# Memory keys two heads to a PSUM bank, memory values in the other two banks

**Profile.** How to read it: one execution, slowest core, us unless ns; L and a number is a source line. 1 busy time by engine, 2 the same in 40 slices (tenths; PEclk the granted TensorE clock), 3 DMA queues, 4 the chain that set the end, 5 groups by cost and what they waited for, 6 DMA issues and landing times.

```text
span 492.4 us, 6228 instructions; the slowest of 8 cores (482.4 to 492.4 us)
## 1 busy us (share of the span) xinstructions
PE 448.4 (91%) x2218; PEld 374.0 (76%) x2218; DVE 338.8 (69%) x630; ACT 270.2 (55%) x407; POOL 100.5 (20%) x50
## 2 busy tenths in 40 slices
PE   8998899999806999999999996989999989999992
PEld 7886688898604787888888875868889988888872
DVE  3584487370104999999999998473786555578893
ACT  4655575370105656666658466445865444477882
POOL 0000000007000255656565553350000000000000
PEclk9999999999956999999999998999999999999998
DMA  6677561558334489999988969635228554989922
GB/s 193 176 220 246 176 192 30 187 122 152 132 124 176 163 266 300 305 320 296 299 244 279 309 201 289 232 108 212 88 73 223 159 155 143 315 250 305 334 97 85
DMA packets 38498, 100.65 MB, mean 204 GB/s; under 512 B 4400, under 2 KB 8512, under 8 KB 38468
## 3 DMA queue, kind: packets, MB, share of 16 engines
q1 hardware_dynamic: 37748, 98.15, 64.2%
q10 hardware_dynamic: 720, 2.11, 1.2%
HBM read 99.16 MB, written 5.29 MB: 212 GB/s over the span
## 4 chain that ended last, share of the span: by engine, by line
PE 51%; DMA 18%; DVE 15%; ACT 7%; issue 6%; POOL 1%; SPq 0%; ACTq 0%; DVEq 0%; POOLq 0%
PE bank L1238 15%; PE bank L1242 15%; PE bank L1240 15%; DMA w_raw<-w_stream 11%; DVE w_lo L938 7%; ACT w_hi L658 3%; DMA xn_raw<-mem_rows 3%; DMA x_raw<-x_turned 3%; PE bank L1346 2%; DVE W L1037 2%; DMA w_raw_own<-w_stream 2%; PE bank L1394 1%; POOL w_lo L608 1%; PE bank L1382 1%; DVE xsq_sum L945 1%
## 5 line engine op out<-in xcount | busy, mean ns | idle before, releaser
L658 ACT ACTIVATE w_hi<-w_raw 128x512 fp32r<-128x512 f32 (+2 forms) x141 | 111.5, 798 | 109.2 <-DMA w_raw<-w_stream 55.4
L938 DVE TENSOR_TENSOR w_lo<-w_raw,w_hi 128x512 fp32r<-128x512 f32 (+2 forms) x119 | 105.6, 898 | 68.8 <-ACT w_hi L658 68.0
L1238 PE MATMUL bank<-w_hi,hn_hi 128*128 128x512 f32 (+2 forms) x304 | 107.8, 389 | 19.0 <-DVE w_lo L938 18.6
L1240 PE MATMUL bank<-w_lo,hn_hi 128*128 128x512 f32 (+2 forms) x304 | 104.2, 377 | 0.0
L1242 PE MATMUL bank<-w_hi,hn_lo 128*128 128x512 f32 (+2 forms) x304 | 104.2, 377 | 0.0
L1238 PEld LDWEIGHTS bank<-w_hi,hn_hi 128*128 128x128 f32 x304 | 57.9, 192 | 31.8 <-DVE w_lo L938 19.4
L608 POOL TENSOR_TENSOR w_lo<-w_raw,w_hi 128x1024 fp32r<-128x1024 f32 (+1 forms) x22 | 52.0, 2361 | 81.1 <-ACT w_hi L658 60.7
L1240 PEld LDWEIGHTS bank<-w_lo,hn_hi 128*128 128x128 f32 x304 | 58.4, 192 | 11.1 <-issue 1.0
L1242 PEld LDWEIGHTS bank<-w_hi,hn_lo 128*128 128x128 f32 x304 | 58.3, 192 | 10.4
L1238 PE MATMUL bank<-hn_hi,w_hi 128*128 128x512 f32 x128 | 40.5, 393 | 4.3 <-DVE w_lo L938 4.3
L1242 PE MATMUL bank<-hn_hi,w_lo 128*128 128x512 f32 x128 | 40.1, 389 | 0.0
(11 more groups left out here) (193 smaller groups left out, 720.1 us busy)
## 6 DMA issues: line engine op xcount, KB each, us to landing
w_raw<-w_stream SPq DMA_DIRECT2D x57, 512.0 KB, 5.4
w_raw<-w_stream SPq DMA_DIRECT2D x81, 256.0 KB, 4.7
x_raw<-x_turned SPq DMA_DIRECT2D x15, 512.0 KB, 5.6
w_raw_own<-w_stream SPq DMA_DIRECT2D x14, 512.0 KB, 5.3
w_raw_out<-w_stream SPq DMA_DIRECT2D x12, 512.0 KB, 5.8
w_raw_early<-w_stream SPq DMA_DIRECT2D x9, 512.0 KB, 4.9
w_raw_idx<-w_stream SPq DMA_DIRECT2D x5, 512.0 KB, 5.7
xn_raw<-mem_rows ACTq DMA_DIRECT2D x4, 512.0 KB, 5.5
```

The costliest lines, as they stand in the source:

```text
L658: act.activation(w_hi[:, n % NW, 0:w], raw, ACT.Copy).then_inc(s.w_high, 1)
L938: dve.tensor_tensor(dst, raw, hi.bitcast(F32), ALU.subtract).then_inc(s.w_low_dve, 1)
L1238: pe.matmul(d, hi, r, start=start, stop=False)
L1240: pe.matmul(d, hi, r, start=False, stop=False)
```

**Old kernel.**

| what | value |
|---|---|
| median of 3 runs | 493.58 us (492.27 to 494.84) |
| the profiled execution's own time | 494.42 us |
| span of its slowest core | 492.4 us |
| spans of the 8 cores | 482.4 to 492.4 us |
| TensorE matmul busy | 448.4 us, 91% |
| VectorE busy | 338.8 us, 69% |
| ScalarE busy | 270.2 us, 55% |

**Task.**

```python
mkv = rms_norm(mem, g_mem[layer]) @ w_mem_kv[layer]      # 256 x 2048 @ 2048 x 1024
mk, mv = jnp.split(mkv, [C_WIDTH], axis=-1)              # keys, values: 4 heads of 128
oc = memory_cross_attention(cq, mk, mv)
y = jnp.concatenate([oa, ob, oc], axis=-1) * jax.nn.silu(gate)
h = h + y @ w_out[layer]
return rms_norm(h, g_final)
```

**Modification.** The key heads 0 and 1 are summed in the two halves of bank 0, the heads 2 and 3 in those of bank 1; only the first matmul into a bank has the start flag. The values go to banks 2 and 3, and wait for the evictions of B's values from those banks. The keys are evicted as two heads and two, instead of three and one. The output's first two column blocks use banks 0 and 1, the third bank 2, the fourth bank 3.

```diff
 def out_parts(n):
     if n < T_OUT2:
-        return [(n - T_OUT, 0, 2), (n - T_OUT, 512, 3)]
+        return [(n - T_OUT, 0, 0), (n - T_OUT, 512, 1)]
     k, c = (2 * (n - T_OUT2), 1024) if n < T_OUT3 else (2 * (n - T_OUT3), 1536)
-    return [(k, c, c // 512 - 2), (k + 1, c, c // 512 - 2)]
+    return [(k, c, c // 512), (k + 1, c, c // 512)]
-FINAL = [(0, 512, T_OUT2, 2), (512, 1024, T_OUT2, 3), (1024, 1536, T_OUT3, 0), (1536, 1792, TICKS, 1), (1792, 2048, TICKS, 1)]
+FINAL = [(0, 512, T_OUT2, 0), (512, 1024, T_OUT2, 1), (1024, 1536, T_OUT3, 2), (1536, 1792, TICKS, 3), (1792, 2048, TICKS, 3)]
...
-                        act.activation(mv[:, t, :], bank[t], ACT.Copy, scale=rstd[:, NB + t:NB + t + 1]).then_inc(s.mv_ready, 1)
+                        act.activation(mv[:, t, :], bank[2 + t], ACT.Copy, scale=rstd[:, NB + t:NB + t + 1]).then_inc(s.mv_ready, 1)
...
                 if n in (T_MV - 1, T_MV):
-                    for h in range(CH - 1) if n < T_MV else (CH - 1,):
-                        if h < CH - 1:
-                            dve.wait_ge(s.mk_done, h + 1)
+                    for h in (0, 1) if n < T_MV else (2, 3):
+                        if h < 2:
+                            dve.wait_ge(s.mk_done, 1)
                         else:
                             dve.wait_ge(s.w_used, T_MV)
-                        dve.tensor_tensor(mk[:, h, :], bank[h][:, 0:NMEM], rstd_b[:, SEQ:SEQ + NMEM], ALU.mult).then_inc(s.mk_ready, 1)
+                        cols = slice(NMEM * (h % 2), NMEM * (h % 2) + NMEM)
+                        dve.tensor_tensor(mk[:, h, :], bank[h // 2][:, cols], rstd_b[:, SEQ:SEQ + NMEM], ALU.mult).then_inc(s.mk_ready, 1)
...
                 for h in range(CH):
-                    if k == 0:
-                        pe.wait_ge((s.bv_evA, s.bv_evD)[h % 2], 2 + h // 2 + 1)
+                    if k == 0 and h % 2 == 0:
+                        pe.wait_ge((s.bv_evA, s.bv_evD)[h // 2], 3)
                     cols = slice(P * h, P * h + P)
-                    last = three([bank[h][:, 0:NMEM]], w_hi[:, n % NW, cols], w_lo[:, n % NW, cols],
-                                 [memT_hi[:, k, :]], [memT_lo[:, k, :]], k == 0, k == KT - 1)
-                    if k == KT - 1 and h < CH - 1:
+                    dst = bank[h // 2][:, NMEM * (h % 2):NMEM * (h % 2) + NMEM]
+                    hi, lo = w_hi[:, n % NW, cols], w_lo[:, n % NW, cols]
+                    pe.matmul(dst, hi, memT_hi[:, k, :], start=k == 0 and h % 2 == 0, stop=False, skip_group_check=True)
+                    pe.matmul(dst, hi, memT_lo[:, k, :], start=False, stop=False, skip_group_check=True)
+                    last = pe.matmul(dst, lo, memT_hi[:, k, :], start=False, stop=k == KT - 1, skip_group_check=True)
+                    if k == KT - 1 and h == 1:
                         last.then_inc(s.mk_done, 1)
...
                 for t in range(2):
                     if k == 0:
-                        pe.wait_ge(s.mk_ready, t + 1)
+                        pe.wait_ge((s.bv_evA, s.bv_evD)[t], 4)
                     cols = slice(P * t, P * t + P)
-                    last = three([bank[t]], memT_hi[:, k, cols], memT_lo[:, k, cols], [w_hi[:, n % NW, 0:512]],
+                    last = three([bank[2 + t]], memT_hi[:, k, cols], memT_lo[:, k, cols], [w_hi[:, n % NW, 0:512]],
                                  [w_lo[:, n % NW, 0:512]], k == 0, k == KT - 1)
```

**Estimate beforehand.** TensorE was taken to bound the kernel where the change acts. The single term, its 1.6 us wait, came off 493.58 us to give 492.0 us, 0.3% less, within 490.4 to 493.6 us.

**After the run.** The edit hardly moved the run time (-0.39%).

With the change the kernel took 492.51 us at the median of 20 runs, against 494.86 us for the kernel before in 20 runs beside them; some of these runs were disturbed (on one die a lower granted clock and longer spans), and all ratios here leave such runs out: 0.9961, 95% interval 0.9943 to 0.998. That is about 0.4% faster, 1.9 us (0.0039 x 494.86), between 1.0 and 2.8 us by the interval.

A forecast was written before the change was run, and what follows sets the result against it.

The forecast's parts named there:

- The term: Before the first matmul of the memory values: TensorE's wait for the eviction of memory key head 0 goes, 1.6 us.
- the half per cent: Whole kernel's time: within 0.5% of before 0.80, faster by over 0.5% 0.14, slower 0.06.
- The wait was taken to reach the end in full: Output stage: expected to shift whole by 1.6 us, as ScalarE's high halves wait 14.3 us for TensorE.
- Two heads in one bank were feared to issue more slowly: Memory keys, where one head follows another in a bank: 0.16 us per place, 5.1 us in all, 497.1 us; chance 4%.
- One small step: VectorE at the key evictions: two evictions behind the next low half shift one by about 0.36 us, unnoticed by TensorE.
- a mere swap of banks that are free by then: Output stage: its column blocks merely swap banks already free by then; no time was counted for it.

**Why the prediction was right.**

The main cause of the 0.4% is one wait: TensorE stood 1.6 us at the start of the memory values, behind VectorE's eviction of a key head from the bank that they were to use. It is gone with the change, and the stretch from the last eviction of B's values to the end is 1.6 us shorter (126.3 to 124.7 us at the median of the cores). With that wait alone put back into the changed kernel, everything else left as the change has it, the ratio to the kernel before was 0.9994 (0.9964 to 1.0023), and the stretch 126.2 to 126.5 us on the four cores on which no other wait grew. With the old banks kept, and only the evictions moved ahead of the next low half on VectorE, the wait also went, the stretch was 124.5 us and the ratio 0.9971 (0.9945 to 0.9998). So what counts is the wait, and the layout of the sums is only one way to be rid of it.

Point by point:

- The forecast was 0.3% less, 1.6 us, from the length of that wait. Measured was 0.39% (0.2 to 0.57%), and 1.6 us in the stretch. The term was of the right size, and it was read from the one row that named it, the longest of TensorE's waits. That the time itself came out close, 492.0 us forecast and 492.51 us measured, is in part luck: the forecast was counted from 493.58 us, the median of three runs, and over 20 runs that base was 494.86 us. That the gain stayed under the half per cent is not settled by these runs, as the interval reaches 0.57%.
- The wait was taken to reach the end in full, since ScalarE's high halves of the weights waited for TensorE and not for weights. They still do: from the last eviction of B's values to the end they waited 16.1 us for TensorE at the median of the cores, 17.9 us before, and TensorE shows no new wait. From ScalarE's first eviction of the memory values to the end it is 54.45 us in both kernels: the whole output stage came forward as it was. In a kernel in which a 2.0 us wait stood at the start of the output instead, that part grew by 2.1 us on the five cores whose clock stayed up. So the stage doesn't swallow a wait that stands ahead of it.
- Two heads in one bank were feared to issue more slowly, 5.1 us in all. The key matmuls start 0.12 us apart in both kernels, also where one head follows the other in a bank, and with the wait put back the changed kernel takes the time of the one before (ratio 0.9994).
- One small step was wrong. VectorE makes the low halves of the weights between the key evictions, and one of them was to come 0.36 us later. Measured from the first key eviction, the first low half came 0.34 us earlier (2.13 us before, 404.42 - 402.63 = 1.79 us after), since one eviction fewer now stands ahead of it, and the next one at the same distance (3.26 us in both). Counted from TensorE's first value matmul, which no longer waits for VectorE, that next one came 1.85 us later than before (4.55 us behind it in place of 2.70). TensorE's wait for a low half was 0.2 us in both kernels.
- The swap of the output's banks was called a mere swap of banks that are free by then. It costs nothing, but the gain depends on it: with the values in banks 2 and 3 and the output's first two blocks still there, TensorE waited 2.0 us for ScalarE's evictions of the values, and the ratio to the kernel before was 1.003 (0.9992 to 1.0067), no gain left.

**What to carry to other kernels.**

An in-order engine that releases a bank late may be late for a reason of its own: here VectorE waited for a weight half that TensorE didn't need for three more tiles, and the eviction stood behind it. Look for two ways out, another bank or another place in the queue; both gave the same here. When banks are moved, follow the chain to the next stage that uses them, or the wait moves along.

**What the runs showed of the hardware.**

How much a wait of TensorE costs depended on the clock behind it, which had not been expected. Behind the 1.6 us wait at the start of the values the granted clock stayed at 1.00 on all eight cores, in the kernel before and again with the wait put back into the changed kernel. With the output's first blocks put back in banks 2 and 3, TensorE waited 2.0 us at the output's start: the clock stayed at 1.00 on five cores and fell to 0.50, 1.2 GHz, on three, where it cost about 1.5 us more. With the keys packed two to a bank but the values still in banks 0 and 1, TensorE waited 1.9 us, ran three matmuls and waited another 1.0 to 1.4 us: the clock fell on all eight, and with 1.7 us more of waits than before the stretch to the end was 4.3 us longer. The Trainium skill ("TensorE: Matmul & The Clock Gate", What's actually happening) says that the default state is throttled and activity releases it; the trace agrees, with 0.50 behind the pause and 1.00 again after some microseconds of matmuls.
